# The inverse in the gated delta rule starts from the transpose of its first factor, copied by ScalarE

## The diff under test

For each tile, before: PE transposed C of level 0 into two banks, and DVE formed X = I - C^T from each bank (two instructions of 128x512). After: PE transposes W = I - C itself, and ACT copies the two banks to X. PE's transposes now wait for W (`wi_first`) in place of C (`ci_ready`), and Z of level 1 waits for the release of the `C0` bank in place of the count `level`, which starts two lower. On DVE the mask of level 1 of tile 1 now comes ahead of both `QK` products, which before stood around the X of tile 1.

```diff
@@ scan_act
                     let_go(post, ("DT", tt, q), ins)
+            for tt in range(TT):
+                for q in range(2):
+                    bank = filled(act, post, ("C0", tt, q))
+                    ins = nc.scalar.activation(XI[tt][:, q * 512:(q + 1) * 512], bank[:, :], ACT.Copy)
+                    let_go(post, ("C0", tt, q), ins)
             for lv in range(1, LEVELS):
@@ scan_dve
-            def inverse_of_pairs(tt):
-
-                for q in range(2):
-                    bank = filled(dve, post, ("C0", tt, q))
-                    ins = nc.vector.tensor_tensor(by_head(XI[tt])[:, 4 * q:4 * q + 4, :], idb[:, 0:4, :], by_head(bank[:, :]), ALU.subtract)
-                    s, k = let_go(post, ("C0", tt, q), ins)
-                    dve.wait_ge(s, k)
+            def next_mask(tt):
+
                 dve.wait_ge(S(f"wi_first{tt}"), 1)
-                dve.sem_inc(S(f"level{tt}"), 2)
                 masked(tt, 1)
 
             decayed("KK", 0)
             begin(0)
             decayed("KK", 1)
-            inverse_of_pairs(0)
+            next_mask(0)
             begin(1)
+            next_mask(1)
             decayed("QK", 0)
-            inverse_of_pairs(1)
             decayed("QK", 1)
@@ PE stream
+            def evacuated(name):
+                b, k = post.at[name]
+                pe.wait_ge(post.free[b], k + 1)
+
             def first_level(tt):
 
-                pe.wait_ge(S(f"ci_ready{tt}"), 1)
+                pe.wait_ge(S(f"wi_first{tt}"), 1)
                 for q in range(2):
                     bank = opened(pe, post, ("C0", tt, q))
                     for h in range(4 * q, 4 * q + 4):
-                        ins = nc.tensor.transpose(bank[:, (h % 4) * P:(h % 4 + 1) * P], CI[tt][:, h * P:(h + 1) * P], ident)
+                        ins = nc.tensor.transpose(bank[:, (h % 4) * P:(h % 4 + 1) * P], WI[tt][:, h * P:(h + 1) * P], ident)
                     closed(post, ("C0", tt, q), ins)
@@
                     for q in range(2):
-                        pe.wait_ge(S(f"level{tt}"), 2 * (lv - 1) + q + 1)
+                        if lv == 1:
+                            evacuated(("C0", tt, q))
+                        else:
+                            pe.wait_ge(S(f"level{tt}"), 2 * (lv - 2) + q + 1)
                         bank = opened(pe, post, ("Z", tt, lv, q))
@@
-                    pe.wait_ge(S(f"level{tt}"), 2 * (LEVELS - 1) + q + 1)
+                    pe.wait_ge(S(f"level{tt}"), 2 * (LEVELS - 2) + q + 1)
                     bank = opened(pe, post, ("UW", tt, q))
```

More of the change, by code:

```diff
@@ L2534, in _ @@
                     closed(post, ("UW", tt, q), ins)
-            def evacuated(name):
-                b, k = post.at[name]
-                pe.wait_ge(post.free[b], k + 1)
             for c in range(3):
```

## The program it belongs to

```python
m = jnp.where(strict, jnp.einsum('bhnid,bhnjd->bhnij', k_beta, kc) * decay, 0.0)
a_mat = m + jnp.eye(C, dtype=jnp.float32)
rhs = jnp.concatenate([vc * bc[..., None], k_beta * jnp.exp(g_cum)[..., None]], axis=-1)
uw = lax.linalg.triangular_solve(a_mat, rhs, left_side=True, lower=True, unit_diagonal=True)
u, w = uw[..., :dh], uw[..., dh:]
attn_intra = jnp.einsum('bhnid,bhnjd->bhnij', qc, kc) * decay
```

## The kernel as it stood

| what | value |
|---|---|
| time, median of 3 runs (lowest to highest) | 1693.77 us (1692.76 to 1696.62) |
| the profiled execution: its own time, its span | 1693.42 us, 1691.6 us |
| PE busy | 1653.0 us, 98% of the span |
| DVE busy | 1244.4 us, 74% |
| ACT busy | 988.3 us, 58% |
| the chain that ended last | PE 88%, DVE 8%, ACT 1%, DMA 1%, issue 1% |

### One profiled run, no edit

How to read it: one execution, slowest core, us unless ns; L and a number is a source line. 1 busy time by engine, 2 the same in 40 slices (tenths; PEclk the granted TensorE clock), 3 DMA queues, 4 the chain that set the end, 5 groups by cost and what they waited for, 6 DMA issues and landing times.

```text
span 1691.6 us, 24574 instructions
## 1 busy us (share of the span) xinstructions
PE 1653.0 (98%) x9478; PEld 1441.1 (85%) x9478; DVE 1244.4 (74%) x1214; ACT 988.3 (58%) x1069; POOL 106.9 (6%) x97
## 2 busy tenths in 40 slices
PE   7999999999899999999999999999999999999998
PEld 6868999898778888888888888888879999979997
DVE  5985545565478898898889898889878468575554
ACT  4245343455357777878777877778765341344443
POOL 1010000000036000000000000002110000000000
PEclk9999999999999999999999999999999899999999
DMA  9405454453059898999989898989975200054450
GB/s 333 151 4 229 181 198 174 150 200 150 24 206 383 335 418 353 399 368 386 423 331 422 333 417 334 420 360 393 373 295 199 100 1 1 1 186 177 185 199 25
DMA packets 53175, 415.17 MB, mean 245 GB/s; under 512 B 6312, under 2 KB 6736, under 8 KB 11888
## 3 DMA queue, kind: packets, MB, share of 16 engines
q1 hardware_dynamic: 49872, 403.65, 61.0%
q0 software_dynamic: 3232, 10.53, 2.0%
HBM read 405.74 MB, written 8.42 MB: 245 GB/s over the span
## 4 chain that ended last, share of the span: by engine, by line
PE 88%; DVE 8%; issue 1%; ACT 1%; DMA 1%; DVEq 0%; SPq 0%; ACTq 0%
PE ps L2013 25%; PE ps L2015 25%; PE ps L2014 25%; DVE big L1789 2%; DVE f L1789 2%; PE ps L2525 2%; PE ps L2349 1%; PE ps L2513 1%; PE ps L2087 1%; DMA ring<-in_ws 1%; PE ps L2101 0%; PE ps L2071 0%; PE ps L2340 0%; PE ps L2459 0%; PE ps L1998 0%
## 5 line engine op out<-in xcount | busy, mean ns | idle before, releaser
L1041 DVE TENSOR_TENSOR wl<-raw,wh 128x2048 fp32r<-128x2048 f32 x194 | 444.2, 2293 | 60.4 <-ACT wh L1036 57.2
L2013 PE MATMUL ps<-wh,f_r 128*128 128x512 f32 (+1 forms) x1216 | 465.3, 383 | 2.0 <-DVE f_r L1755 1.7
L2014 PE MATMUL ps<-wl,f_r 128*128 128x512 f32 (+1 forms) x1216 | 459.8, 378 | 0.0
L2015 PE MATMUL ps<-wh,f_r 128*128 128x512 f32 (+1 forms) x1152 | 435.5, 378 | 0.0
L1036 ACT ACTIVATE wh<-raw 128x2048 fp32r<-128x2048 f32 x192 | 368.3, 1918 | 97.1 <-PE ps L2015 55.0
L2013 PEld LDWEIGHTS ps<-wh,f_r 128*128 128x128 f32 x1216 | 228.8, 188 | 45.1 <-DVE f_r L1755 1.9
L2014 PEld LDWEIGHTS ps<-wl,f_r 128*128 128x128 f32 x1216 | 228.9, 188 | 41.2
L2015 PEld LDWEIGHTS ps<-wh,f_r 128*128 128x128 f32 x1152 | 216.6, 188 | 40.8
L2013 PE MATMUL ps<-ht_t_r,wh 128*128 128x256 f32 x832 | 237.6, 286 | 1.3 <-DVE h_t_r L796 1.0
L2014 PE MATMUL ps<-h_t_r,wh 128*128 128x256 f32 x832 | 236.5, 284 | 0.0
L2015 PE MATMUL ps<-ht_t_r,wl 128*128 128x256 f32 x832 | 236.4, 284 | 0.0
(11 more groups left out here) (444 smaller groups left out, 2169.2 us busy)
## 6 DMA issues: line engine op xcount, KB each, us to landing
raw<-in_ws SPq DMA_DIRECT2D x195, 1024.0 KB, 11.4
raw<-in_ws SPq DMA_DIRECT2D x49, 2048.0 KB, 7.8
big<-in_ws SPq DMA_DIRECT2D x48, 1024.0 KB, 11.1
f<-in_ws SPq DMA_DIRECT2D x24, 1024.0 KB, 10.6
ring<-in_ws SPq DMA_DIRECT2D x4, 2048.0 KB, 17.5
items<-big SPq DMA_DIRECT2D x8, 512.0 KB, 13.7
gb<-in_gains SPq DMA_DIRECT2D x5, 512.0 KB, 14.5
ring<-in_ws SPq DMA_DIRECT2D x2, 1024.0 KB, 13.6
```

The costliest lines, as they stand in the source:

```text
L1041: nc.vector.tensor_tensor(half_of(wl, h % SPLIT), ring_half(h % HALVES), half_of(wh, h % SPLIT).bitcast(F32), ALU.subtract).then_inc(S("sp ...
L2013: first = nc.tensor.matmul(bank, xh, h, start=start, stop=False)
L2014: nc.tensor.matmul(bank, xh, l, start=False, stop=False)
L2015: return first, nc.tensor.matmul(bank, xl, h, start=False, stop=stop)
```

## Timing with the edit

Change in run time: -0.28%.

The changed kernel took 1689.49 us (median of 15 runs, 1684.47 to 1693.46), the kernel before 1693.31 us on the same chip (15 runs): the medians lie 3.82 us apart. The ratio of the runs is 0.9972, with a 95% interval of 0.9962 to 0.9981, which is 3.2 to 6.4 us less. The profiled execution took 1689.49 us, with a span of 1687.6 us.

The account below looks back on a forecast made before the run. Where the change acts, PE was bound by DVE at one place; 2.7 us of idle plus 1.3 and 0.5 of slow clock gave about 4.5 us, all on PE's path, hence 1689.3 us, between 1687.6 and 1691.8.

Parts of the forecast that it names:

- TensorE's idle before Z of tile 1: Level 1: PE idles 2.68 us for DVE's mask of tile 1; the change removes it, gaining 2.7 us.
- the low clock that followed the idle: Z of tile 1 and the next eight products run at clock 0.61; full clock gains 1.3 and 0.5 us.
- both parts of the change together: On DVE, X removed (2.8 us) and mask before query decays: the mask of tile 1 ends near 1399.7 us.
- some 0.4 us of slack at Z of level 2: PE comes 4 us earlier, DVE's level-1 subtractions about 3; free banks narrowly take up the 1.5 us.
- the strongest way to the other side: DVE releases banks late at Z of tile 1 and level 2; half clock follows, near 1697.5 us; slower: chance 0.03.
- at one place only: Where the change acts, DVE bounds PE only before Z of tile 1, by 2.68 us of idle.
- the transposes of W start about when those of C had started: PE's transposes for X start about when they did, since W of tile 1 is ready near 1398.4 us.
- the gain would pass through to the end: Behind level 1 PE is busy 184.48 of the last 191 us, so the gain, about 4.5 us, reaches the end.

## Looking back

### Why the prediction was right, and where a step was off

The measured 1689.49 us stand beside a forecast of 1689.3, and the main cause is the one forecast. That the two times agree to 0.2 us is partly luck: single executions of the changed kernel spread over 9 us, and two terms that the forecast left out partly offset each other. What can be compared closely is the stage, the stretch of a trace from VectorE's first W to the weight split behind the last state. **TensorE had to wait for VectorE before the second tile of level 1, and the change took from VectorE the work that made it late: forming the two X, 2.8 us. With X copied by ScalarE but the query decays of tile 0 left ahead of the mask of tile 1, the stage shrank by 4.39 us; the complete change shrank it by 4.28 us; the new order with X left on VectorE gave 0.52 us.**

- The forecast put 2.7 us on TensorE's idle before Z of tile 1. The time from the start of Z of tile 0 to that of tile 1 fell from 4.63 to 1.79 us, by 2.84. This step was right.
- It put 1.3 and 0.5 us on the low clock that followed the idle. From the start of Z of tile 1 to Z of level 2 it now takes 8.93 us instead of 10.66, 1.73 less. In the trace before, the granted clock is 0.50 from 1405 to 1407 us, the 1.2 GHz level, and 1.00 again, 2.4 GHz, from 1408.6 to 1410. Matmuls put into the idle of the kernel before, with all else left, also gave 8.93 us at a clock of 1.00, so the idle caused the slow stretch. The Trainium skill, page "TensorE: Matmul & The Clock Gate", section "Part 1: The HAM clock gate (the "warmup" mystery)", describes the same two levels: an idle TensorE falls to half rate, a busy one is let back to 2.4 GHz. The trace agrees, with 0.50 after the idle and 1.00 later.
- It let both parts of the change together, X off VectorE and the mask ahead of the query decays, bring the mask forward. The second part was not needed: with X on ScalarE and the old order, the decays (1.41 us) fit ahead of the mask, which in that trace ended at 1400.74 us, before TensorE's turn at 1400.92. With X on VectorE the early mask only handed the wait to the next in line, the query decay whose PSUM bank Z of tile 1 needs.
- It said that TensorE's coming 4 us earlier, VectorE only 3 us, would be absorbed by free banks, with some 0.4 us of slack at Z of level 2. That step failed: TensorE waited 0.30 us there and lost 0.56 us up to the end of the stage. After the first W, VectorE came to the subtractions of level 1 3.06 us earlier than before and TensorE to its first products 4.33 us earlier, much as forecast, but the slack was not there. A pair of subtractions takes 1.41 us, and with a gap of 0.23 us behind it while VectorE is the late one, it is 1.63 us from pair to pair. The fourth pair ended at 1413.42 us, and the second half of Z would have started at about 1413.07 (the first half started at 1412.18, and eight such matmuls take 0.89 us). With two VectorE instructions (1.29 us) moved from ahead of level 1 to the last level, the wait was gone at the same pace and the stage 0.56 us shorter still.
- As the strongest way to the other side, it let TensorE idle twice for banks released late, with the half clock after each. No idle came at Z of tile 1, and the 0.30 us of level 2 left the granted clock at 1.00.
- It said that VectorE holds TensorE up at one place only, and let the transposes of W start about when those of C had started. There was a second place: before, TensorE waited 0.39 us for C of tile 1 ahead of its transposes, with X of tile 0 among VectorE's work in front. With that X gone, the transposes had no such wait and Z of tile 0 started 0.27 us sooner; with X left on VectorE and only the order changed, it did not. The two terms above (2.84 and 1.73 us), this 0.27 and the loss of 0.56 make up the stage's 4.28 us, where 4.5 were forecast.
- It said the gain would pass through to the end. From the end of the stage to the end of the span it took 218.05 us before and 217.97 after. This step was right.

### What to carry to other kernels

An engine's idle is priced by what ends it, and the price includes the clock behind it: the 2.84 us by which Z of tile 1 came late cost 1.73 us more here. Take work off the engine that is late before reordering it: a reorder alone moved the wait to the next dependency, here a PSUM bank that the postponed work had still to release. After the gain, look for the engine that has become second latest; in this kernel it was VectorE again, one level later.

### What the runs showed of the hardware

With X left on VectorE and only the order changed, TensorE idled 2.18 us and the granted clock fell: the 2.90 us behind the idle had a mean of 0.66. Behind the idle of 0.30 us in the changed kernel it stayed at 1.00. The five single-precision matmuls of 128x512 that filled the idle of the kernel before appeared as ten rows and took 4.30 us together, 0.86 us for each matmul. ScalarE copied a bank of 128x512 from PSUM in 0.59 us (two in a row took 1.08), while VectorE's subtraction of a bank took 0.69 (two in a row took 1.41).

The 15 runs of the changed kernel spread over 9 us, and the mean granted clock with them: it was 0.993 in the fastest (1684.47 us), 0.988 in the slowest (1693.46 us). That spread is twice the gain, so how the gain divides had to be read from stages of the traces and not from the totals.
